# Attention scores and state reads of two chunks in one step, on two row halves of TensorE

### Which function is being tuned?

```python
inter = einsum('bhtk,bhkv->bhtv', qc * exp(b), S)          # state read
A     = einsum('bhtk,bhtsk,bhsk->bhts', qc, decay, kc)     # scores, s <= t
intra = einsum('bhts,bhsv->bhtv', A, vc)
o     = inter + intra
S_new = exp(b_last) * S + einsum('bhsk,bhsv->bhkv', kc * exp(b_last - b), vc)
...
o = rmsnorm(o, gla_norm_gain) * silu(g_gla)
```

### What does the change do?

The queries are stored once, unpadded, and written by one VectorE instruction of 128 partitions per pair in place of two of 64. A score step now covers two chunks: it issues eight matmuls of 128 columns, alternately on rows 0 to 63 and 64 to 127, and the two heads of a pair go to different PSUM banks. A step that reads the state does the same, and after the two half-row reads of each pair and chunk come the two full-row matmuls of scores by values into the same banks. Masks, squares, norms and gates now take one row half's heads of two chunks at a time in place of four heads of one chunk; their number and size stay the same. The zeroing of the padded queries goes. The lists of steps of all engines and the banks are new throughout.

```diff
-        QP = ring("qp", 2, [128, 4, 2, 128], BF16)
+        QT = ring("qT", 2, [128, 512], BF16)
...
-            def score(i, c, at=None):
-                b = bank(at, ("at", i, c), dve_gla, "am", i, c)
+            def score(i, s2, at=None):
+
+                b = [bank(at[hh], ("at", i, s2, hh), dve_gla, "am", i, s2, hh) for hh in range(2)]
...
                 for p in range(2):
-                    ins = e.matmul(out=b[:, p * 256:(p + 1) * 256], lhsT=KT[p][:, c * 128:(c + 1) * 128], rhs=QP[p][:, c, :, :],
-                                   start=True, stop=True)
-                ins.then_inc(pe_gla.sem, pe_gla.step("at", i, c))
+                    for k in range(2):
+                        cols = slice((2 * s2 + k) * 128, (2 * s2 + k + 1) * 128)
+                        for hh in range(2):
+                            rows = slice(hh * 64, (hh + 1) * 64)
+                            ins = e.matmul(out=b[hh][:, (2 * p + k) * 128:(2 * p + k + 1) * 128], lhsT=KT[p][rows, cols], rhs=QT[p][rows, cols],
+                                           start=True, stop=True, skip_group_check=True)
+                            if p and k:
+                                ins.then_inc(pe_gla.sem, pe_gla.step("at", i, s2, hh))
...
+            def gla(i, s2, at=None):
+
+                b = [bank(at[hh], ("ot", i, s2, hh), dve_gla, "mg", i, s2, hh) for hh in range(2)]
...
                 for p in range(2):
-                    if n:
-                        e.matmul(out=b[:, p * 256:(p + 1) * 256], lhsT=SBF[(n - 1) % 5][:, p, :], rhs=QP[p][:, c, :, :],
-                                 start=True, stop=False, skip_group_check=True)
-                    for hh in range(2):
-                        h = 2 * p + hh
-                        ins = e.matmul(out=b[:, h * 128:(h + 1) * 128], lhsT=VT[c][:, h * 128:(h + 1) * 128], rhs=AM[c % 2][:, h, :],
-                                       start=(n == 0), stop=True, skip_group_check=True)
-                ins.then_inc(pe_gla.sem, pe_gla.step("ot", i, c))
+                    for k in range(2):
+                        c = 2 * s2 + k
+                        n = 4 * i + c
+                        o = slice((2 * p + k) * 128, (2 * p + k + 1) * 128)
+                        for hh in range(2 if n else 0):
+                            rows = slice(hh * 64, (hh + 1) * 64)
+                            e.matmul(out=b[hh][:, o], lhsT=SBF[(n - 1) % 5][rows, p, :], rhs=QT[p][rows, c * 128:(c + 1) * 128],
+                                     start=True, stop=False, skip_group_check=True)
+                        for hh in range(2):
+                            h = 2 * p + hh
+                            ins = e.matmul(out=b[hh][:, o], lhsT=VT[c][:, h * 128:(h + 1) * 128], rhs=AM[hh][:, p, k, :],
+                                           start=(n == 0), stop=True, skip_group_check=True)
+                            if p and k:
+                                ins.then_inc(pe_gla.sem, pe_gla.step("ot", i, s2, hh))
...
             def query(i, p):
...
-                for hh in range(2):
-                    rows = slice(hh * 64, (hh + 1) * 64)
-                    e.tensor_tensor(out=QP[p][rows, :, hh, :], in0=ps("proj", i, C_Q + p)[rows, :].rearrange("p (c n) -> p c n", c=4),
-                                    in1=FB[p][rows, :].rearrange("p (c n) -> p c n", c=4), op=ALU.mult).then_inc(
-                        dve_low.sem, dve_low.step(("qp0", "qp")[hh], i, p))
+                e.tensor_tensor(out=QT[p][:], in0=ps("proj", i, C_Q + p)[:], in1=FB[p][:], op=ALU.mult).then_inc(
+                    dve_low.sem, dve_low.step("qp", i, p))
...
-            def set_query(p):
-                e.memset(QP[p][:], 0.0).then_inc(dve_set.sem, dve_set.step("qp", p))
```

The end of TensorE's list, from the last scores on, as it was and as it is:

```diff
-            gla(3, 1, at=3)
-            score(3, 3, at=1)
-            update(3, 1, at=4)
-            norm_sum(3, 2, at=2)
-            out(3, 0, 1, at=6)
-            norm_sum(3, 1, at=0)
-            out(3, 0, 0, at=7)
-            gla(3, 3, at=1)
-            out(3, 2, 1, at=2)
-            norm_sum(3, 3, at=0)
-            out(3, 2, 0, at=6)
-            out(3, 1, 1, at=5)
-            out(3, 1, 0, at=7)
+            gla(3, 1, at=(4, 3))
+            carry_transpose(at=1)
+            norm_sum(3, 1, 1, at=0)
+            norm_sum(3, 1, 0, at=2)
+            out(3, 1, 0, at=5)
+            out(3, 1, 1, at=6)
+            out(3, 0, 1, at=7)
+            out(3, 2, 1, at=1)
+            out(3, 0, 0, at=0)
+            out(3, 2, 0, at=2)
```

More of the change, by code:

```diff
@@ L407, in out @@
                 q.wait_ge(wout_in[hf], 0)
-                q.wait_ge(dve_gla, "mg", i, t)
+                for hh in range(2):
+                    q.wait_ge(dve_gla, "mg", i, t // 2, hh)
                 for kc in range(KC):
@@ L419, in out_quarter @@
                 cols = slice(k % 2 * 256, (k % 2 + 1) * 256)
-                q.wait_ge(dve_gla, "mg", 3, 3)
+                for hh in range(2):
+                    q.wait_ge(dve_gla, "mg", 3, 1, hh)
                 for j in range(4):
@@ L591, in tensor_program @@
-            score(0, 3, at=6)
+            gate_logits(0, 1, at=5)
+            query(0, 1, at=7)
+            gate(0, 2, at=1)
+            d_conv_in(at=3)
+            gate(0, 3, at=6)
+            key(0, 1, at=5)
+            conv(0, 0, 1, at=0)
+            conv(0, 0, 2, at=2)
+            key_transpose(at=3)
+            conv(0, 0, 0, at=5)
             val(0, 0, 0, 2, at=7)
+            val(0, 2, 0, 2, at=1)
+            val(0, 3, 0, 2, at=4)
             val(0, 0, 2, 4)
-            val(0, 1, 0, 2, at=2)
+            val(0, 1, 0, 2, at=6)
@@ L595, in tensor_program @@
+            val(0, 2, 2, 4)
+            score(0, 1, at=(3, 5))
             val(0, 0, 4, 6)
-            val(0, 2, 0, 2, at=1)
-            score(0, 0, at=3)
-            val(0, 2, 2, 4)
+            val(0, 3, 2, 4)
+            val(0, 3, 4, 6)
+            val(0, 1, 2, 4)
+            val(0, 1, 4, 6)
             val(0, 2, 4, 6)
-            val(0, 3, 2, 4)
-            score(0, 2, at=4)
+            val(0, 2, 6, 8)
             val(0, 0, 6, 8)
-            val(0, 2, 6, 8)
-            val(0, 1, 2, 4)
@@ L621, in tensor_program @@
[L621 to L636, removed]
@@ L721, in tensor_program @@
[L721 to L727, removed]
-            conv(2, 2, 1, at=1)
-            gate(2, 3, at=5)
-            score(2, 1, at=6)
-            update(2, 0, at=7)
-            d_update(0, 0, at=2)
-            conv(2, 1, 1, at=4)
-            conv(2, 3, 0, at=6)
-            conv(2, 0, 2, at=2)
-            out(1, 2, 1, at=3)
@@ L789, in tensor_program @@
-            conv(3, 0, 1, at=0)
-            gate(3, 1, at=3)
-            conv(3, 1, 0, at=2)
-            out(2, 2, 1, at=1)
-            out(2, 2, 0, at=4)
-            conv(3, 1, 2, at=5)
-            gate(3, 2, at=2)
-            conv(3, 1, 1, at=7)
-            update(3, 0, at=0)
-            query(3, 0, at=1)
-            out(2, 0, 0, at=3)
-            conv(3, 2, 0, at=4)
-            out(2, 3, 0, at=7)
-            score(3, 1, at=2)
-            score(3, 0, at=1)
-            out(2, 0, 1, at=0)
@@ L837, in tensor_program @@
-            out_quarter(3, at=0)
+            val(0, 1, 6, 8)
+            conv(0, 0, 3, at=0)
+            conv(0, 1, 1, at=2)
+            update(0, 0, at=1)
+            score(0, 0, at=(7, 6))
+            conv(0, 1, 2, at=0)
+            conv(0, 2, 0, at=6)
+            val(0, 3, 6, 8)
+            conv(0, 1, 0, at=7)
+            update(0, 1, at=1)
+            gla(0, 0, at=(6, 4))
+            conv(0, 2, 1, at=7)
+            norm_sum(0, 0, 1, at=0)
+            conv(0, 2, 2, at=5)
+            norm_sum(0, 0, 0, at=3)
@@ new lines, in tensor_program @@
+            conv(0, 2, 3, at=2)
+            x_transpose(1, 0, at=7)
+            conv(0, 1, 3, at=1)
+            conv(0, 3, 0, at=0)
+            val(1, 0, at=3)
+            x_transpose(1, 1, at=7)
+            conv(0, 3, 1, at=4)
+            x_transpose(1, 2, at=6)
+            conv(0, 3, 3, at=3)
+            val(1, 1, at=7)
+            gla(0, 1, at=(0, 1))
+            x_transpose(1, 3, at=5)
+            conv(0, 3, 2, at=4)
+            norm_sum(0, 1, 0, at=6)
+            norm_sum(0, 1, 1, at=7)
@@ new lines, in tensor_program @@
+            query(1, 0, at=5)
+            gate(1, 2, at=2)
+            key(1, 0, at=7)
+            low(1, at=6)
+            conv(1, 2, 2, at=4)
+            gate_logits(1, 1, at=0)
+            out(0, 0, 1, at=3)
+            gate_logits(1, 0, at=6)
+            gate(1, 1, at=1)
+            out(0, 3, 0, at=3)
+            conv(1, 0, 1, at=6)
+            query(1, 1, at=2)
+            out(0, 1, 1, at=0)
+            d_low(at=3)
+            d_conv("c", at=7)
+            d_conv("u", at=1)
@@ new lines, in tensor_program @@
+            val(1, 2, at=5)
+            d_gate_logits(at=3)
+            out(0, 1, 0, at=2)
+            gate(1, 0, at=0)
+            conv(1, 0, 0, at=1)
+            out(0, 2, 1, at=7)
```

(461 more changed lines are left out.)

1001 lines of the change are left out of this document (323 added, 678 removed).

### What did one profiled run look like?

The page is one execution under the profiler, slowest core; times in us unless marked ns, Lnnn a source line. Parts: engine busy times, 40 slices in busy tenths (PEclk is TensorE's granted clock), DMA queues, the critical chain, the costliest instruction groups (busy, mean ns, idle before and its releaser), DMA issues.

```text
span 315.6 us, 6189 instructions; the slowest of 8 cores (313.0 to 315.6 us)
## 1 busy us (share of the span) xinstructions
PE 297.2 (94%) x1877; PEld 147.9 (47%) x1911; DVE 218.6 (69%) x313; ACT 201.5 (64%) x431; POOL 82.7 (26%) x128
## 2 busy tenths in 40 slices
PE   7779989999999999999999999999899999999991
PEld 2444434445445445556444444554444444444551
DVE  5726634589456766889577379899766847857885
ACT  3627817586448587857877583776555867667665
POOL 1995011224300000252200024486420001333000
PEclk9999999999999999999999999999999999999998
DMA  7999999999940387348102519678583431050025
GB/s 181 192 161 162 155 161 220 239 198 194 202 88 3 115 244 176 135 102 142 60 19 81 186 32 231 158 138 222 150 205 129 117 86 66 0 201 0 2 86 199
DMA packets 33776, 42.93 MB, mean 136 GB/s; under 512 B 14472, under 2 KB 23440, under 8 KB 33488
## 3 DMA queue, kind: packets, MB, share of 16 engines
q1 hardware_dynamic: 28128, 30.42, 36.9%
q0 software_dynamic: 5328, 11.77, 22.5%
q10 hardware_dynamic: 288, 0.35, 0.3%
HBM read 38.10 MB, written 10.95 MB: 155 GB/s over the span
## 4 chain that ended last, share of the span: by engine, by line
PE 55%; DMA 26%; POOL 6%; DVE 4%; issue 4%; ACT 3%; ACTq 0%; DVEq 0%; SPq 0%; POOLq 0%
PE ps L303 31%; PE ps L413 15%; DMA w_in_bf<-w_in_l 14%; DMA X<-x_all 6%; DMA y<-X 4%; POOL w_in_bf L2133 4%; PE ps L338 3%; DMA hT<-xs 2%; PE ps L435 1%; DVE xs L1521 1%; ACT junk L849 1%; DVE X L1758 1%; DVE X L1667 1%; DVE qp L1572 1%; PE ps L403 1%
## 5 line engine op out<-in xcount | busy, mean ns | idle before, releaser
L303 PE MATMUL ps<-hT,w_in_bf 128*128 128x512 bf16 x726 | 168.7, 379 | 5.2 <-DMA w_in_bf<-w_in_l 2.8
L303 PEld LDWEIGHTS ps<-hT,w_in_bf 128*128 128x128 bf16 x752 | 71.6, 98 | 86.9 <-issue 5.8
L849 ACT ACTIVATE junk<-X 128x1024 bf16<-128x1024 f32 x30 | 31.6, 1053 | 15.9 <-DVE X L1660 8.7
L2175 POOL COPY carry<-hp 128x2 f32<-128x2 f32 x16 | 4.2, 270 | 123.7 <-DVE hp L1623 123.2
L1636 DVE SCALAR_TENSOR_TENSOR fb<-hp,idp_sb,fb 128x512 f32<-128x512 f32 x32 | 31.3, 979 | 5.3 <-ACT fb L1001 4.2
L935 ACT ACTIVATE fs<-ps 128x512 f32<-128x512 f32 x32 | 19.0, 592 | 23.1 <-PE ps L303 14.6
L338 PE MATMUL ps<-w_v_bf,hT 128*128 128x512 bf16 x125 | 29.9, 379 | 1.7 <-ACT vt L948 0.8
L413 PE MATMUL ps<-w_out_bf,mixG 128*128 128x512 bf16 x118 | 30.7, 379 | 0.3 <-issue 0.2
L413 PE MATMUL ps<-w_out_bf,mixC 128*128 128x512 bf16 x119 | 30.6, 379 | 0.0
L1660 DVE TENSOR_TENSOR X<-ps,X 128x512 f32<-128x512 f32 x30 | 20.4, 686 | 14.2 <-PE ps L413 12.1
L2180 POOL TENSOR_TENSOR fb<-fb,fs 128x512 f32<-128x512 f32 x16 | 21.6, 1351 | 28.6 <-DVE fb L1636 15.1
(11 more groups left out here) (176 smaller groups left out, 415.2 us busy)
## 6 DMA issues: line engine op xcount, KB each, us to landing
X<-x_all SPq DMA_DIRECT2D x25, 512.0 KB, 5.4
y<-X SPq DMA_DIRECT2D x15, 512.0 KB, 2.8
w_in_bf<-w_in_l POOLq DMA_DIRECT2D x24, 256.0 KB, 23.2
w_out_bf<-w_out_l POOLq DMA_DIRECT2D x2, 1024.0 KB, 55.9
X<-gla_in SPq DMA_DIRECT2D x8, 256.0 KB, 6.1
gla_s<-X SPq DMA_DIRECT2D x8, 256.0 KB, 5.6
w_v_bf<-w_v_l POOLq DMA_DIRECT2D x4, 256.0 KB, 22.7
X<-x_all POOLq DMA_DIRECT2D x2, 512.0 KB, 36.9
```

Source lines behind the costliest of these rows:

```text
L303: ins = e.matmul(out=b[:], lhsT=w_in[:, c, kc, :], rhs=HT[i % 2][:, kc, :], start=(kc == 0), stop=(kc == KC - 1))
L849: e.activation(out=junk[:], in_=src[:], func=AF.Square, accum_out=st[:, n, 0:1]).then_inc(act_norm.sem, act_norm.step("sum", *name))
```

### How long did it take before?

| | before |
|---|---|
| time, median of 3 runs | 316.71 us (316.25 to 316.78) |
| profiled execution | 317.19 us |
| its span, slowest core | 315.6 us |
| TensorE (PE) matmuls busy | 297.2 us, 94% of the span |
| VectorE (DVE) busy | 218.6 us, 69% |
| ScalarE (ACT) busy | 201.5 us, 64% |
| share of PE on the chain that ended last | 55% |

### Did it help?

Change in run time: +1.6%.

The changed kernel is slower: 321.91 us, median of 4 executions (321.66 to 322.24), against 316.69 us before; the ratio is 1.0164 with a 95% interval of 1.0146 to 1.0183, so 5.2 us were lost.

A forecast was written before the change was run, and what follows sets the result against it. TensorE's column stream was taken to bound the kernel. Half rows side by side save 3.4 us, entries give back 2.7 us, so 0.7 us gained: 316.0 us, range 312.6 to 320.0 us.

The forecast's parts named there:

- What bounds the kernel: TensorE's column stream, busy 69.4 and 68.2 of 70 us in two stretches; VectorE has some 20 us to spare.
- Taking one of two query writes off VectorE: One query write per pair leaves VectorE, 8 x 0.69 = 5.5 us; given no direct gain in time.
- Two row halves side by side, 3.4 us saved: On TensorE, 32 padded scores and 30 state reads of 0.11 us, 6.8 us in all, take half if side by side.
- The price of entering and leaving the half rows: On TensorE, 38 entries at 0.07 us, an estimated quarter of the state update's 0.28 us excess, give back 2.7 us.
- The scores: 32 padded score matmuls on TensorE, 0.11 us each, were to take half; they enter the halves 8 times.
- The new lists: Reordered steps move waits both ways; a gap up to 1 us at the last norm, the rest neutral.
- The slower end: Each of 38 TensorE entries costs the full 0.28 us, 10.6 us against 3.4, ending near 324 us; slower overall had 0.38.

### Why was the prediction wrong?

The forecast was 316.0 us, a small gain, in a range of 312.6 to 320.0; measured were 321.91 us.

**What bounds the kernel: right.** The forecast took TensorE's stream of matmuls for what sets the time. It is in both kernels: between 80 and 150 us a matmul is in flight for 69.4 of 70 us in either, at a granted clock of 1.00. Taking one of two query writes off VectorE, 5.7 us of busy time, was given no gain, and none shows: a kernel that keeps the single write, with full rows throughout, still took 1.0046 times the time before.

**Two row halves side by side, 3.4 us saved: right as a mechanism.** In the trace of the changed kernel the two half-row matmuls of a pair start 3 to 4 ns apart, and in a run of pairs the next pair follows after some 0.056 us, the time of one matmul of 128 columns on full rows. So a read of a pair streams for half as long as the padded one.

**The price of entering and leaving the half rows: here the prediction failed.** It read an excess of 0.28 us per entry from the state update, a step of eight matmuls on column halves, and then charged a quarter of it, 0.07 us, without a row for the discount. The trace shows 0.38 us for a pair of half-row reads and the two full-row matmuls behind it; without any change between the two kinds it would be 3 x 0.055 = 0.165 us. The difference, 0.215 us, is the price of one round trip from full rows to half rows and back, three times what was assumed. Scores enter 8 times and reads 30 times: 38 x 0.215 = 8.2 us against 3.4 us saved, a loss of 4.8 us, where 5.2 us were measured.

The state update's row gives this price, but not as it was read. Its 0.28 us counts 0.16 us of idle time behind the state update, on core 6. TensorE's list has a norm's sum at that place, and core 6's trace holds 14 of the 16 such sums: the idle time is where a matmul has no record. Core 2's trace of the kernel before holds all 16 (L378 scores, L367 state update, L403 the norm's sum, L413 output projection):

```profile
292.75 0.38 PE L378 MATMUL ps<-qp,kT 128*128 128x256 bf16 x2
293.07 0.41 PE L367 MATMUL ps<-vt,kz 128*64 128x128 bf16 x8
293.41 0.39 PE L403 MATMUL ps<-sq,cbf 128*128 128x512 bf16 x1
293.64 1.03 PE L413 MATMUL ps<-w_out_bf,mixG 128*128 128x512 bf16 x4
```

The norm's sum follows the update after 293.41 - 293.07 = 0.34 us, 0.12 us more than four pairs side by side would take. On entry, which the forecast did not count, two scores of 0.11 us reach from 292.75 to 292.97, and the update starts 0.10 us later. Together that is 0.22 us per entry. Charged in full, 38 of them are 8.4 us against 3.4, a loss of 5.0 us. That the misread 0.28 us came near the measured price is luck: it had one part that was not there and lacked another.

**The main cause, shown by experiments.** The round trips of the state reads are most of the loss. With the same matmuls in the same lists, but all half-row reads of a step issued ahead of its full-row matmuls (one round trip in place of four), a step fell from 1.43 to 0.79 us and the kernel from 1.0164 to 1.0033 times the time before. With the state reads over full rows (no round trips, twice the array time) a step took 0.90 us and the kernel 1.0024 times the time before. Both compute something other than the reference and serve to find the cause only. So some 1.3 of the 1.64% hang on how often TensorE goes between half rows and full rows, not on the half-row matmuls, the coarser steps or the new order.

**The scores.** They were counted with 1.8 us of gain less the price. A score step on half rows takes 0.33 us and some 0.1 us on entry, one on full rows 0.45 us: next to nothing is gained. With the scores put on full rows as well, the kernel took 1.0046 times the time before (1.0024 to 1.0069), not told apart from 1.0024 (1.0005 to 1.0043).

**The new lists.** They were taken as neutral but for a gap of up to 1 us at the last norm, where three projections in place of four stand behind the last state read. A gap of 0.7 us came, but at another place, ahead of the norm's sum: TensorE waits there for a ScalarE square, since the list has no projection left between the last state read and the sum. That the size fits is luck. A second new wait, 0.6 us for a bank that the masks free, was not foreseen, and one of 0.4 us went. With all the half rows undone or grouped the kernels still stand 0.2 to 0.5% above the one before, and the two new waits are still in the trace with full rows throughout; that they are the rest fits their size, 0.9 us net or 0.3%, but was not tried.

**The slower end.** The forecast's strongest way to it, the full 0.28 us for each of the 38 entries and 324 us, had the right mechanism. It got no chance of its own, and its 324 us lay outside the stated range.

The Trainium skill, page "TensorEngine Tiling (Array Packing)", section "Key Properties", states that a change of the tiling mode drains TensorE, and that a change of tile alone does not. The traces agree as far as they go: pairs of half-row matmuls in a row follow each other at about 0.056 us, and each change back or forth costs about 0.1 us; what TensorE does in that time they do not show.

### What carries over to other kernels?

Packing two small matmuls side by side pays only where enough of them follow each other: count how often the stream changes between halves and full rows, and set that count times the measured round trip (0.215 us here) against the array time saved (0.055 us for each pair of 128-column matmuls here), so that four pairs in a row are about break-even. Before half-row and full-row matmuls are alternated into one sum, see whether the halves can be grouped at all: here the grouped order left four sums open in one bank and did not compute the reference any more. When a row of the same kind has a price for the very thing that the change adds, take that price, and demand a row for any discount. And before idle time is read as a price, compare the row with the list of steps and with another core: a trace can lack a matmul at that place.

### What did the runs show of the hardware?

The change between half rows and full rows costs about alike in both directions. On the way in it is 0.09 us ahead of the first half-row matmul: with the reads of a step grouped, they start at 290.50 us, where the projections before them reach to 290.41. On the way out, the full-row matmul starts 294.31 - 294.15 = 0.16 us after the pair, where a pair in a run of halves is followed by the next after about 0.055 us. Within the runs of halves there is no such gap. The column halves of the state update cost the same in the kernel before, 0.10 us on entry and 0.12 us on leaving.

Whether TensorE waits there for running matmuls to end or cannot load the next weights ahead was not separated. In the changed kernel's trace both begin late together: the weight load of the full-row matmul behind a pair starts only 4 ns ahead of it, where within a run of halves a load starts some 55 ns ahead of its matmul.
